# Layer 0's output, PLE and gate products: from split 128-token matmuls to unsplit fp32 matmuls of 32-token column tiles

### What is the reference?

```
    y = jnp.concatenate([a * jax.nn.silu(nz), o * jax.nn.silu(hz)], axis=-1).astype(x.dtype)
    return y @ w_out                                     # the end of layer 0's mixer
...
    for i in range(DEPTH):
...
        x = _layernorm(DEEPNORM_ALPHA * x + y, post_ln_g[i], post_ln_b[i])
        x = x + (p[i] @ ple_w[i]) * jax.nn.sigmoid(x @ ple_gate_w[i])
...
    a, b, z = jnp.split(x @ w_in, 3, axis=-1)            # layer 1, a causal convolution of 31 taps follows
    u = a * jax.nn.sigmoid(b)
```

### What was edited?

The core needs 96 token rows at layer 0's end, not 128: its 64, and 30 before them for the convolution. With 32-token tiles that is three tiles by four column blocks, twelve products for each 128 rows of a weight, which fill four 32-column tiles of the array three times over. So `out0`, `ple0` and `gate0` become whole steps: two steps hold one 128-row piece of the weight (`packed_steps`), the even one gives four matmuls, the odd one eight, in plain fp32. Their results lie in three PSUM banks: partitions 32 to 127 of bank c are the 96 tokens of column block c, and partitions 0 to 31 of bank c are token tile c of column block 3. Everything on the tokens of layer 0's end (`XQ`, `RES`, `PLE`, the gate) is laid out that way, 1536 columns wide.

- `DEEP` moves from `b0` to `out0`, so the ring of 14 begins there. `block_done` frees an even block only with its odd one.
- The splits of these 64 blocks (two of `gate0_0` were made on POOL) and of `y` and `x1` fall away.
- All four column blocks of `out0` end at the same step, and so do those of `gate0`: residual, statistics, sigmoid and the transposes stand in a row behind the last step. The sums of the three quarter pieces are gathered by small copies, the normalisation's scale and shift get a column pair for each bank, and ACT copies `LNG` and `LNB` into the new layout.
- POOL clears the 32 unused token columns of `a2_whole`. ACT gathers the core's 64 rows for layer 1 in `XOWN`, after `b0` has begun.

```diff
+KINDS = {"keys": 2, "w1": 4, "values": 8, "tokens": 8, "ple": 4, "own": 16, "own_ple": 2,
+         "packed": 32, "packed_ple": 4}
+TILES = 3
+TAIL = BLOCK
...
-    + [(f"out0_{c}", "tokens") for c in range(NB)] + [("ple0", "ple")] + [(f"gate0_{c}", "tokens") for c in range(NB)]
+    + [("out0", "packed"), ("ple0", "packed_ple"), ("gate0", "packed")]
...
-DEEP = FIRST["b0"]
+DEEP = FIRST["out0"]
+WHOLE = [i >= DEEP for i in range(STEPS)]
...
-TURNS |= {f"x1_0{c}": FIRST["gate0_0"] + (-3, -2, 0, 1)[c] for c in range(NB)}
+TURNS |= {f"x1_0{c}": FIRST["gate0"] + (-1, 1, 3)[c] for c in range(TILES)}
...
-TURNS |= {f"x2_{c}": LAST[f"gate0_{c}"] + 2 for c in range(NB)}
+TURNS |= {f"x2_{c}": FIRST["b0"] + (-1, 1, 2)[c] for c in range(TILES)}
...
-            return gemm_done(i - DEPTH)
+            return block_done(i - DEPTH)
...
+        def block_done(i):
+
+            return gemm_done(i + 1 if WORK[i][1][:6] == "packed" and WORK[i][2] % 2 == 0 else i)
...
+                    end = {"packed": KC, "packed_ple": PLE_K}[kind] - 1
+                    tail_w = w_whole(t - late_half, BLK, BLK)
+                    if late_half == 0:
+                        for m in range(TILES):
+                            mm(g(name, 0)[TAIL + m * BLOCK:TAIL + (m + 1) * BLOCK, :], tokens(m), w_whole(t, 0, BLK), k == 0, k == end)
+                        last = mm(g(name, 0)[0:TAIL, :], tokens(0), tail_w, k == 0, k == end)
+                    else:
+                        for c in range(1, TILES):
+                            mm(g(name, c)[0:TAIL, :], tokens(c), tail_w, k == 0, k == end)
+                            for m in range(TILES):
+                                last = mm(g(name, c)[TAIL + m * BLOCK:TAIL + (m + 1) * BLOCK, :], tokens(m), w_whole(t, (c - 1) * BLK, BLK),
+                                          k == 0, k == end)
...
+                if t == LAST["gate0"]:
+                    act.wait_ge(*gemm_done(t))
+                    for c in range(TILES):
+                        f(sgate[c][:, :], g("gate0", c), ACT.Sigmoid).then_inc(S("gate_sg"), 1)
...
+                if t == LAST["out0"]:
+                    dve.wait_ge(*gemm_done(t))
+                    dve.wait_ge(S("xq_landed"), 16)
+                    for c in range(TILES):
                         res = part(RES, c, BLK)
-                        stt(res, part(XQ, c, BLK), ALPHA, g(name), op0=ALU.mult, op1=ALU.add).then_inc(S("res_ready"), 1)
+                        stt(res, part(XQ, c, BLK), ALPHA, g("out0", c), op0=ALU.mult, op1=ALU.add).then_inc(S("res_ready"), 1)
                         dve.wait_ge(S("res_ready"), c + 1)
                         step(dve.bn_stats(stats[:, 6 * c:6 * (c + 1)], res))
+                    own()
+                    for c in range(TILES):
+                        at_ = TAIL + c * BLOCK
+                        step(dve.tensor_copy(stats[at_:at_ + BLOCK, 6 * TILES:6 * NB], stats[0:TAIL, 6 * c:6 * (c + 1)]))
```

More of the change, by code:

```diff
@@ L87, in laid_out @@
 def laid_out():
-    first, last, work, banks, before, user = {}, {}, [], {}, {}, [None] * NT
+    first, last, work, banks, before, user = {}, {}, [], {}, {}, [None] * (NT + 2)
     turn = 0
@@ L94, in laid_out @@
         last[name] = len(work) - 1
-        if kind in ("values", "ple"):
+        if kind == "values":
             banks[name] = tuple(range(NT))
+            turn = 0
+        elif kind[:6] == "packed":
+            banks[name] = (NT - 1, NT, NT + 1) if kind == "packed_ple" else tuple(range(TILES))
             turn = 0
@@ L192, in emptied @@
         return ("values_act", 2 * k + n + 1) if n < 2 else ("values_dve", 2 * k + n - 1)
-    if kind == "ple":
-        return "ple_ready", n + 1
+    if name in ("out0", "ple0", "gate0"):
+        return {"out0": "res_ready", "ple0": "ple_ready", "gate0": "gate_sg"}[name], n + 1
     if name[-3:-1] == "1_":
         return {"out1_": "res1_ready", "ple1_": "ple1_ready", "gate1_": "gate1_sg"}[name[:-1]], c + 1
-    if name[:3] == "out" or name[:4] == "gate":
-        return ("res_ready" if name[0] == "o" else "gate_sg"), c + 1
     signal, before = {
@@ L283, in later @@
             return at(late[0] - 4 * cols, name, cols, dt)
-        XQ, RES, LNG, LNB, PLE = [later(n, D) for n in ("XQ", "RES", "LNG", "LNB", "PLE")]
+        LNG, LNB = [later(n, D) for n in ("LNG", "LNB")]
+        XQ, RES, PLE = [later(n, TILES * BLK) for n in ("XQ", "RES", "PLE")]
         lnrow, RESP, PLEP = later("lnrow", D), later("RESP", PAIRS * BLK), later("PLEP", PAIRS * BLK)
+        XOWN, sgate2 = later("XOWN", PAIRS * BLK), later("sgate2", BLK)
         U = later("U", KC * P)
@@ L519, in inputs @@
             def inputs(name):
[L521 to L524, removed]
+                return lambda b, k: b[:, k * T + Q0:(k + 1) * T], (x_hi, x_lo)
             def gemm(t):
@@ L602, in gemm @@
                 else:
-                    bank_wait(name, n)
+                    k, late_half = n // 2, n % 2
                     if n == 0:
-                        pe.wait_ge(S("p_landed"), 16)
-                    for k in range(PLE_K):
-                        last = mm(g(name, n), part(p_raw, k, P), w_at(w_raw, t % RAW, k * BLK, BLK), k == 0, k == PLE_K - 1)
+                        bank_wait(name, 0)
+                        if name == "ple0":
+                            pe.wait_ge(S("p_landed"), 16)
+                            pe.wait_ge(S("o_taken"), BATCHES)
@@ L947, in branch_outputs @@
                         f(stage[j % 2][:, :], g(name), ACT.Sigmoid).then_inc(S("z_sg"), 1)
[L948 to L955, removed]
+                    if j < 2 and t == TURNS[f"y{j}"]:
+                        act.wait_ge(*turned(f"y{j}"))
+                        f(yT[:, j * BLK:(j + 1) * BLK], tb(f"y{j}")[:, :], ACT.Copy).then_inc(S("yT_ready"), 1)
             def square_root(n, rows):
@@ L1424, in norm_and_gate @@
+                    step(dve.tensor_copy(both, ln[:, 0:4:3].unsqueeze(1).broadcast_to([P, TILES, 2])))
+                    own()
+                    for c in range(TILES):
+                        at_ = TAIL + c * BLOCK
+                        step(dve.tensor_copy(both[0:TAIL, c, :], ln[at_:at_ + BLOCK, 0:4:3]))
+                    own()
+                    dve.wait_ge(S("ln_tails"), 2)
+                    for c in range(TILES):
                         res = part(RES, c, BLK)
-                        step(stt(res, res, ln[:, 0:1], part(LNG, c, BLK), op0=ALU.subtract, op1=ALU.mult))
+                        step(stt(res, res, ln[:, 8 + 2 * c:9 + 2 * c], part(LNG, c, BLK), op0=ALU.subtract, op1=ALU.mult))
@@ L1426, in norm_and_gate @@
                         own()
-                        stt(res, res, ln[:, 3:4], part(LNB, c, BLK), op0=ALU.mult, op1=ALU.add).then_inc(S("x1_ready"), 1)
-                    name = f"gate0_{c}"
-                    if t == LAST[name]:
-                        sg = sgate[c % 2][:, :]
+                        stt(res, res, ln[:, 9 + 2 * c:10 + 2 * c], part(LNB, c, BLK), op0=ALU.mult, op1=ALU.add).then_inc(S("x1_ready"), 1)
+                if t == LAST["gate0"]:
+                    dve.wait_ge(S("ple_ready"), TILES)
+                    for c in range(TILES):
```

148 lines of the change are left out of this document (82 added, 66 removed).

### Where does the old version spend its time?

One profiled execution on the slowest core, in us unless ns is written; L12 is line 12 of the kernel. 1 busy time (PEld: TensorE's weight loads), 2 busy tenths in 40 slices (PEclk: granted clock), 3 DMA queues, 4 the chain that ended last, 5 costly groups with the idle time before them and its releaser, 6 DMA issues.

```text
span 893.9 us, 9424 instructions; the slowest of 8 cores (881.6 to 893.9 us)
## 1 busy us (share of the span) xinstructions
PE 817.0 (91%) x3636; PEld 551.9 (62%) x3636; DVE 467.7 (52%) x672; ACT 369.0 (41%) x489; POOL 91.2 (10%) x42
## 2 busy tenths in 40 slices
PE   8999999999999999989988788899999999776765
PEld 5788878877787888768877576577544443211110
DVE  5644463354123565677778777888135786400200
ACT  5414463245333766676368656677101000320100
POOL 0000000005222233334100020200200000000000
PEclk9999998999999999999999989999999999799999
DMA  9935395349222122122348999899999999999996
GB/s 265 301 116 168 107 307 174 95 136 304 79 71 71 48 71 65 54 77 91 114 131 284 295 313 306 274 299 326 330 334 330 326 335 328 333 325 338 329 334 209
DMA packets 54228, 196.51 MB, mean 220 GB/s; under 512 B 6052, under 2 KB 6436, under 8 KB 54052
## 3 DMA queue, kind: packets, MB, share of 16 engines
q1 hardware_dynamic: 54184, 195.91, 67.9%
HBM read 195.36 MB, written 0.52 MB: 219 GB/s over the span
## 4 chain that ended last, share of the span: by engine, by line
PE 55%; DMA 23%; DVE 13%; ACT 4%; issue 2%; SPq 1%; POOL 0%; ACTq 0%; DVEq 0%
PE G L513 48%; DMA w_raw<-wall_in 17%; DMA w_more<-wall_in 6%; DVE w_parts L1085 6%; PE pv L513 3%; ACT w_parts L812 2%; PE turn_scores L619 2%; PE turn_scores L513 2%; DVE conv L1486 1%; DVE products L1484 1%; PE side L513 1%; SPq L457 1%; ACT L896 0%; DVE kpT L1246 0%; DVE RES L1425 0%
## 5 line engine op out<-in xcount | busy, mean ns | idle before, releaser
L812 ACT ACTIVATE w_parts<-w_raw 128x1024 fp32r<-128x1024 f32 x192 | 200.4, 1056 | 120.3 <-PE G L513 74.4
L1085 DVE TENSOR_TENSOR w_parts<-w_raw,w_parts 128x1024 fp32r<-128x1024 f32 x158 | 192.9, 1247 | 95.9 <-ACT w_parts L812 94.8
L513 PE MATMUL G<-w_parts,x_hi 128*128 128x512 f32 x640 | 204.9, 402 | 13.3 <-DVE w_parts L1085 7.4
L513 PE MATMUL G<-x_hi,w_parts 128*128 128x512 f32 x512 | 164.5, 396 | 2.7 <-DVE w_parts L1085 1.4
L513 PEld LDWEIGHTS G<-w_parts,x_hi 128*128 128x128 f32 x640 | 119.3, 191 | 43.9 <-DVE w_parts L1085 10.0
L513 PE MATMUL G<-w_parts,x_lo 128*128 128x512 f32 x320 | 126.1, 394 | 0.0
L499 POOL TENSOR_TENSOR w_parts<-w_raw,w_parts 128x1024 fp32r<-128x1024 f32 x34 | 81.8, 2411 | 407.3 <-ACT w_parts L812 407.3
L513 PEld LDWEIGHTS G<-x_hi,w_parts 128*128 128x128 f32 x512 | 96.1, 188 | 26.0 <-issue 3.0
L513 PE MATMUL G<-x_lo,w_parts 128*128 128x512 f32 x256 | 99.7, 390 | 0.0
L513 PE MATMUL G<-w_parts,a_hi 128*128 128x512 f32 x256 | 85.2, 415 | 5.9 <-DVE w_parts L1085 5.9
L513 PE MATMUL G<-w_more,a_whole 128*128 128x512 f32 (+1 forms) x216 | 79.9, 614 | 0.0
(11 more groups left out here) (240 smaller groups left out, 692.2 us busy)
## 6 DMA issues: line engine op xcount, KB each, us to landing
w_raw<-wall_in SPq DMA_DIRECT2D x268, 512.0 KB, 7.0
w_more<-wall_in SPq DMA_DIRECT2D x92, 512.0 KB, 16.4
x_raw_a<-xT_in SPq DMA_DIRECT2D x4, 512.0 KB, 9.0
x_raw_b<-xT_in SPq DMA_DIRECT2D x4, 512.0 KB, 14.5
XQ<-xq_in SPq DMA_DIRECT2D x1, 1024.0 KB, 11.8
par<-par_in SPq DMA_DIRECT2D x1, 653.0 KB, 17.2
out<-XQ SPq DMA_DIRECT2D x4, 128.0 KB, 7.7
p_raw<-pT_in SPq DMA_DIRECT2D x1, 256.0 KB, 10.2
```

The costliest lines, as they stand in the source:

```text
L513: return pe.matmul(o, l, r, start=start, stop=stop)
L812: f(w_at(w_hi, i % SPLIT, 0, W_COLS), w_at(w_raw, i % RAW, 0, W_COLS), ACT.Copy).then_inc(S("w_hi"), 1)
L1085: tt(w_at(w_lo, i % SPLIT, 0, W_COLS), w_at(w_raw, i % RAW, 0, W_COLS), w_at(w_hi, i % SPLIT, 0, W_COLS).bitcast(F), ALU.subtract).then_in ...
```

### What were the times without the change?

| | before |
|---|---|
| median of 3 runs | 891.95 us (891.4 to 892.99) |
| the profiled execution | 895.67 us, span of its slowest core (core 2) 893.9 us |
| spans of the 8 cores | 881.6 to 893.9 us |
| TensorE busy (its matmuls) | 817.0 us, 91% |
| VectorE, ScalarE, GpSimd busy | 467.7 us (52%), 369.0 us (41%), 91.2 us (10%) |
| moved by DMA | 196.51 MB, mean 220 GB/s |
| chain of work that ended last | PE 55%, DMA 23%, DVE 13%, ACT 4% |

### What was expected?

Loads set the end from 625 us; in layer 0's end six slots starved the queue. Loads -11.0 and residual -0.8 gave -11.8 us on the profiled execution; 10 taken for the median, 882.0 us, forecast 878 to 884, range 877 to 889.

### Faster or slower?

Run time went down by 1.0%.

The changed kernel takes 884.45 us (median of 5 runs, 884.17 to 887.71), the kernel before 892.52 (5 runs, 891.4 to 895.47): a ratio of 0.9899, with a 95% interval of 0.9855 to 0.9943. The profiled execution took 884.17 us. Some executions, whatever the kernel, ran some per cent longer with part of the cores at a lower granted clock; ratios here compare only those in which that was not so, and the first four runs of the experiments (17 slots, throw-away products, six slots, unpacked; 905.9, 908.9, 916.2 and 948.2 us), which fell on a chip where the kernel before took 922.7 us in that way, are left out of the argument.

What follows compares the result with a forecast made beforehand.

Steps and rivals of the forecast that it cites:

- The loads in layer 0's end: Layer 0's end: 14 slots without splits let loads run at 331 GB/s, saving 11.0 us on core 2.
- the second rival: Layer 0's end: the rate does not come, transfers stay slow; 885 to 888 us, chance 0.13.
- PE's packed step: Packed products of layer 0's end: four tiles run at once, 1.29 us a step, under the loads' 1.584.
- The third: Packed products: weight loads don't hide behind matmuls, 1.62 us a step; about 890 us, chance 0.08.
- the last rival: Packed products: only two of four tiles run at once, 2.57 us a step; 949 us, chance 0.06.
- The normalisation: Behind out0's last step: the gate starts some 10.2 us later, PE is 2.3 us late, and 14 slots hide it.
- The gate's end: Between gate and b0: serial work delays b0 by about 4.0 us, costing nothing while the ring isn't full.
- The ring: Layer 1, to a3's end: PE is 18 us behind, 20.4 may be lost, so 2 are spare; loss 0.
- The first rival: Layer 1: 4 us more lateness fills the ring, losing 2 to 4 us between a2 and z0; 884 to 886, chance 0.15.
- The sum: Whole kernel: 11.8 us less on the profiled execution; for the median 8.2 to 11.8, taken as 10, giving 882.0 us.

Runs made afterwards that it cites:

- 17 slots: Three slots more in the ring, 17 instead of 14, from the output product on, against the changed kernel: 887.0 us, ratio 0.9882 to the kernel before.
- throw-away products: Changed kernel plus unused 32-row products on PE between the gate's last product and b0's first: 887.37 us, ratio 0.9876 to the kernel before.
- six slots: Changed kernel with its packed products, but the ring of 14 begins at b0, leaving six slots from out0 to the gate: 897.48 us, ratio 1.0015.
- unpacked: Kernel before without splits, ring of 14 from out0, out0 and gate0 as whole fp32 128-token steps, no 32-token tiles: 895.87 us, ratio 0.9981.
- the other order: Changed kernel with the eight products of each odd step issued tile by tile instead of bank by bank: 888.4 us, ratio 0.9884.
- the late gate: Changed kernel plus two VectorE operations that change nothing, between the gate's sigmoid and its multiplication: 897.9 us, ratio 1.0016 to the kernel before.

### Why it came so: the prediction's steps one by one

- **The loads in layer 0's end** (-11.0 us on core 2, -7.8 on core 0, -7.1 on core 4, each with 0.8 for the smaller residual): 328 to 346 GB/s from 505 to 614 us on these three cores. Layer 0's end took 10.9, 7.2 and 6.8 us less than before on them, 0.9 to 1.4 short of the terms. The six-slot run shows that the slots carry it, not the missing splits alone. This settles the second rival: with deep slots the rate came.
- **PE's packed step** (1.29 us, bounds 1.29 and 1.61): 10.48 us for four pairs, 1.31 us a step with the tail. The third and the last rival fall, and neither depends on the order of the products.
- **The normalisation** (gate 10.2 us behind `out0`, hidden): from the first residual at 558.52 to the gate's first product at 568.60 it is 10.1 us on core 0, and the loads ran at 341 GB/s meanwhile. That the cover is the ring, not luck, shows in the 288 GB/s with six slots (core 4; 238 to 328 over the eight).
- **The gate's end** (4.0 us): from the end of the gate's last products (615.58) to `b0`'s first (619.14) 3.6 us on core 0. On five of eight cores `b0`'s first two steps then took 5.1 to 6.5 us instead of 3.67. The prediction had this clock in a rival only, and its sum without it.
- **The ring** ("2 us are spare. I take a loss of 0"): this step failed, in two terms. The reserve was too large: it reckoned with 3.4 us for a load, a row of an idle queue. In a full ring a load takes 5.5 to 5.8 us. By the prediction's own formula that leaves 22.2 - 5.5 + 1.6 = 18.3 us to lose instead of 20.4, and the lateness that it foretold for the end of `a3`, 18 us, uses all of it (`a3`'s last block landed at 714.6 us and was used up at 733.2 on core 0, 18.6 us). And the clock behind the gate's end was put at nothing: where it fell, PE was up to 3 us later after `b0`'s first two steps. In a full ring the lateness can hardly grow; with 17 slots, where it can, it is 17.0 to 19.2 us on the six cores named above, on all of which `b0`'s first steps were slow, and 15.4 to 17.5 with throw-away products as well. What the clock is worth shows in the hole's blocks. In the three profiles with 14 slots and no throw-away products (the changed kernel twice, and the other order) they took 58.3 us in the mean of the ten cores on which `b0`'s first steps kept their pace, and 60.1 on the fourteen on which they did not; before it was 57.0, and with the throw-away products 57.3. So of the 3.1 us lost on the fourteen, 1.8 go with the clock; that the rest is the smaller reserve alone is argued, not shown. The first rival named the place (between `a2` and `z0`), the clock, the price and the time, 884 to 886 us, and the median lies there and not in the forecast's 878 to 884; but it asked for 4 us more lateness, and at most 3 were seen. By the rates the hole costs 35 x (1 - 304/331) = 2.9 us on core 0, 3.2 on core 2, 2.1 on core 4 (311 GB/s).
- **The sum.** The stage shrank from 383.2 to 374.2 us on core 2, from 378.7 to 373.3 on core 0, from 375.7 to 370.8 on core 4: 9.0, 5.4 and 4.9 us, where the terms gave 11.8, 8.6 and 7.9. On each core 2.8 to 3.2 us are missing: the hole's blocks took 3.4, 2.3 and 1.6 us more than before, layer 0's end brought 0.9, 1.4 and 1.1 less than its terms, and the rest of the stage differs by -1.5 to +0.2. The cores enter the stage as before (497.0 to 504.0 us, before 498.2 to 504.2). So the median fell by 8.1 us, not by 10, and came out 2.4 above the predicted 882.0. So the hole is the larger part of the shortfall, and not all of it. What closing it is worth in time stays open, since that gave 3.2 us on one chip and nothing that can be measured on another. That the time lies in the stated range although a step failed owes something to the range's width: it takes in the first rival.

### What carries over to other kernels?

Where loads set the pace, cost a change by the whole stretch that its buffers have to cover: serial work at one place is free only while the lateness of all places behind it still fits into the ring. Reckon that reserve with the time of a load when the ring is nearly full, not with the time of a load alone, and count in it what the clock may cost behind a wait. Two halves of a change, each worth nothing alone, may be worth half a per cent to one per cent together, so undo each by itself before calling one of them the cause.

### What did the runs show of the hardware?

Four 32-column tiles over the same 128 rows run at once at 512 columns in fp32: 96 records in 10.48 us, 0.109 us a record, against 0.429 for a whole-array record. Their weight loads cost nothing that shows. The page of the Trainium skill that the prediction weighed (TensorE: Matmul & The Clock Gate, Part 3) would have had them add up. Another page of the Trainium skill, TensorEngine Tiling (Array Packing), Key Properties, says that different tiles can load weights and multiply in parallel; the trace agrees with that one.

DVE's operations with two inputs in SBUF took 2.53 us instead of 0.69 while POOL broadcast a row, in the kernel with the late gate. SBUF — State Buffer of the Trainium skill (Who interferes with whom) says that a DVE instruction with two SBUF inputs contends with a GpSimd instruction that reads SBUF. The timeline agrees: the first of the two ended at 627.14 us, the end of the broadcast being 626.74. In the changed kernel the broadcast on core 1 begins at 615.22 us, just behind the last such operation, so the gate's end is nearer to this loss than its profile lets one guess.

After one and the same wait of 2.24 us the granted clock fell to the lower level on some cores and not on others (0.52 on core 1 and 1.00 on core 0 from 614 to 620 us), and throw-away products in that wait held it up on all eight (1.00 on each from 606 to 624 us).
